# Nine tiles of a hybrid mixer block, each unrolled and attending to its own number of key tiles

## The edit

Each of the nine tiles is written out on every engine, with its own number of history key tiles: 4 for tile 0, n - 1 for tile n. Blocks of scores are at most 512 wide, the last one as wide as is needed; semaphores count single blocks. Tile 1 has no history. Clearing kh on GpSimd and its reset on VectorE go. The second block is not touched by the diff.

```diff
-            SHORT, LONG = NPAST, NT
-            assert SHORT < NT - 1
+
+
+            HIST = lambda n: n - 1 if n else NPAST
+            HB = lambda n: (HIST(n) + 3) // 4
+            HIST_BEFORE = lambda n: sum(FH * HB(m) for m in range(n))
+            KEYS_BEFORE = lambda n: sum(FH * (HB(m) + 1) for m in range(n))
+            KEY_BANK = lambda n, h, c: 5 + h % 3 if HB(n) == 0 else 6 - c if HB(n) == 1 else 5 + (c + 1) % 3
...
-                with sp.Fori(0, NT - 1) as t:
-                    rows = bass.ds(t * P, P)
-                    stores(t + 1, P, o["kp"][rows, :], o["vp"][rows, :], o["fp"][rows, :], xmid[rows, :], a["x_prompt"][rows, :], a["x_prompt"][bass.ds(t * P + P, P), :])
-                rows = slice(SEQ - P, SEQ)
-                stores(NT, P, o["kp"][rows, :], o["vp"][rows, :], o["fp"][rows, :], xmid[rows, :], a["x_prompt"][rows, :], None)
+                for t in range(NT):
+                    rows = slice(t * P, t * P + P)
+                    stores(t + 1, P, o["kp"][rows, :], o["vp"][rows, :], o["fp"][rows, :], xmid[rows, :], a["x_prompt"][rows, :], a["x_prompt"][t * P + P:t * P + 2 * P, :] if t < NT - 1 else None)
...
-                pool.memset(kh[:, :, :], 0.0).then_inc(sem("kh_clear"), 1)
...
-                    prev(pe, sem("pT_exp"), n * 24)
+                    prev(pe, sem("pT_exp"), KEYS_BEFORE(n))
...
-                        pe.wait_ge(sem("hist_reset"), 1)
...
-                        for c in range(HT // 4):
-                            i = h * (HT // 4) + c
+                        for c in range(HB(n)):
+                            i = h * HB(n) + c
+                            w = min(512, HT * P - 512 * c)
                             if i >= 2:
-                                pe.wait_ge(sem("hist_max"), n * 8 + (i - 1) * (8 // (4 * (HT // 4))))
-                            pe.matmul(bank[6 + i % 2][0:T, :], qT[0:AUG, h, 0:T], kh[0:AUG, h, 512 * c:512 * c + 512], start=True, stop=True)\
-                                .then_inc(sem("hist_scores"), 8 // HT)
+                                pe.wait_ge(sem("hist_max"), HIST_BEFORE(n) + i - 1)
+                            pe.matmul(bank[6 + i % 2][0:T, 0:w], qT[0:AUG, h, 0:T], kh[0:AUG, h, 512 * c:512 * c + w], start=True, stop=True)\
+                                .then_inc(sem("hist_scores"), 1)
...
-                    HB = HT // 4
-
                     def by_key(h):
-                        for c in range(HB + 1):
-                            i = h * (HB + 1) + c
-                            bk = 5 + (c + 1) % 3 if HB == 2 else (5, 6)[c == 0]
-                            if h:
-                                pe.wait_ge(sem("pT_exp"), n * 24 + (i - HB) * (24 // (4 * (HB + 1))))
-                            if c < HB:
-                                for j in range(4):
+                        for c in range(HB(n) + 1):
+                            i = h * (HB(n) + 1) + c
+                            bk = KEY_BANK(n, h, c)
+                            if h and HB(n):
+                                pe.wait_ge(sem("pT_exp"), KEYS_BEFORE(n) + i - HB(n))
+                            elif h == 3:
+                                pe.wait_ge(sem("pT_exp"), KEYS_BEFORE(n) + 1)
+                            if c < HB(n):
+                                for j in range(min(4, HT - 4 * c)):
                                     mm = pe.matmul(bank[bk][:, j * P:j * P + T], kh[0:AUG, h, (4 * c + j) * P:(4 * c + j + 1) * P], qT[0:AUG, h, 0:T],
                                                    start=True, stop=True)
                             else:
                                 pe.matmul(bank[bk][0:T, 0:T], kc[0:AUG, h, 0:T], qT[0:AUG, h, 0:T], start=True, stop=False)
                                 mm = pe.matmul(bank[bk][0:T, 0:T], maskq[0:T, 0:T], ident[0:T, 0:T], start=False, stop=True)
-                            mm.then_inc(sem("key_scores"), 24 // (4 * (HB + 1)))
+                            mm.then_inc(sem("key_scores"), 1)
...
-                        pe.wait_ge(sem("pT_exp"), n * 24 + 6 * (h + 1))
+                        pe.wait_ge(sem("pT_exp"), KEYS_BEFORE(n) + (HB(n) + 1) * (h + 1))
                         probs, own = ((pT, pT[:, 8, :]), (pT2, pown))[h % 2]
                         for j in range(HT):
                             pe.matmul(bank[2][0:T, h * 65:h * 65 + 65], probs[:, j, 0:T], vh[:, j, h, :], start=(j == 0), stop=False)
-                        pe.matmul(bank[2][0:T, h * 65:h * 65 + 65], own[0:T, 0:T], vt[0:T, h, :], start=False, stop=True).then_inc(sem("pv"), 1)
+                        pe.matmul(bank[2][0:T, h * 65:h * 65 + 65], own[0:T, 0:T], vt[0:T, h, :], start=(HT == 0), stop=True).then_inc(sem("pv"), 1)
...
-                tile(0, NPAST)
-                with pe.Fori(0, SHORT) as t:
-                    tile(t + 1, SHORT)
-                with pe.Fori(SHORT, NT - 1) as t:
-                    tile(t + 1, LONG)
-                tile(NT, LONG, last=True)
+                for n in range(NT + 1):
+                    tile(n)
...
-                            if c < HB:
-                                ins = act.activation((pT, pT2)[h % 2][:, 4 * c:4 * c + 4, 0:T], bank[bk][:, :].rearrange("p (j n) -> p j n", j=4)[:, :, 0:T], ACT.Exp)
+                            if c < HB(n):
+                                w = min(4, HT - 4 * c)
+                                ins = act.activation((pT, pT2)[h % 2][:, 4 * c:4 * c + w, 0:T], bank[bk][:, :].rearrange("p (j n) -> p j n", j=4)[:, 0:w, 0:T], ACT.Exp)
                             else:
                                 ins = act.activation((pT[0:T, 8, 0:T], pown[0:T, 0:T])[h % 2], bank[bk][0:T, 0:T], ACT.Exp)
-                            ins.then_inc(sem("pT_exp"), per)
+                            ins.then_inc(sem("pT_exp"), 1)
...
-                    if keep_at is not None:
+                    if 0 < n < NT:
                         act.wait_ge(sem("pv"), n * 4 + 4)
-                        act.activation(kh[0:AUG, :, bass.ds(keep_at * P, P)], kc[0:AUG, :, :], ACT.Copy)
-                        act.activation(vh[:, bass.ds(keep_at, 1), :, :].rearrange("p a h d -> p (a h d)"), vt[:, :, :].rearrange("p h d -> p (h d)"), ACT.Copy).then_inc(sem("hist_kept"), 1)
+                        act.activation(kh[0:AUG, :, (n - 1) * P:n * P], kc[0:AUG, :, :], ACT.Copy)
+                        act.activation(vh[:, n - 1, :, :].rearrange("p h d -> p (h d)"), vt[:, :, :].rearrange("p h d -> p (h d)"), ACT.Copy).then_inc(sem("hist_kept"), 1)
...
-                        for c in range(HT // 4):
-                            i = h * (HT // 4) + c
-                            inc = 8 // HT
-                            dve.wait_ge(sem("hist_scores"), n * 8 + (i + 1) * inc)
-                            dve.tensor_reduce(mh[0:T, h, c + 1:c + 2], bank[6 + i % 2][0:T, :], X, ALU.max).then_inc(sem("hist_max"), inc)
-                    dve.wait_ge(sem("hist_max"), n * 8 + 8)
-                    then(dve.tensor_reduce(mx[0:T, :], mh[0:T, :, 0:1 + HT // 4], X, ALU.max))
+                        for c in range(HB(n)):
+                            i = h * HB(n) + c
+                            w = min(512, HT * P - 512 * c)
+                            dve.wait_ge(sem("hist_scores"), HIST_BEFORE(n) + i + 1)
+                            dve.tensor_reduce(mh[0:T, h, c + 1:c + 2], bank[6 + i % 2][0:T, 0:w], X, ALU.max).then_inc(sem("hist_max"), 1)
+                    prev(dve, sem("hist_max"), HIST_BEFORE(n + 1))
+                    then(dve.tensor_reduce(mx[0:T, :], mh[0:T, :, 0:1 + HB(n)], X, ALU.max))
...
-                dve.memset(fcar[:, :], 0.0)
-                dve.wait_ge(sem("pT_exp"), 24)
-                dve.memset(kh[64:65, :, :], GONE).then_inc(sem("hist_reset"), 1)
-                dve.wait_ge(sem("hist_reset"), 1)
-                start = then.n
-                for tiles, HT in (((0, SHORT), SHORT), ((SHORT, NT - 1), LONG)):
-                    with dve.Fori(*tiles) as t:
-                        then.loop(t, per, start)
-                        tile(t + 1, HT)
-                then.base, then.n = 0, start + per * (NT - 1)
-                tile(NT, LONG, last=True)
+                then(dve.memset(fcar[:, :], 0.0))
+                for n in range(1, NT + 1):
+                    tile(n)
```

More of the change, by code:

```diff
@@ L320, in _, with tile @@
                     mm.then_inc(sem("past_turned"), 1)
-                def tile(n, HT, last=False):
-                    T = T_OF(n)
+                def tile(n):
+                    T, HT, last = T_OF(n), HIST(n), n == NT
                     pe.wait_ge(sem("hT_dve"), n + 1)
@@ L502, in _, with tile @@
                     act.wait_ge(sem("past_turned"), j + 1)
-                    if j == 0:
-                        act.wait_ge(sem("kh_clear"), 1)
                     act.activation(kh[0:AUG, :, j * P:(j + 1) * P], bank[6][0:AUG, :].rearrange("p (h n) -> p h n", h=FH), ACT.Copy).then_inc(sem("past_kept"), 1)
```

(24 more changed lines are left out.)

## The program it belongs to

```python
def fox_block(q, k, v, Fq, Fk, qpos, kpos):
    s = einsum('bqhd,bkhd->bhqk', q, k) * FOX_HEAD_DIM ** -0.5
    s = s + (Fq[..., :, None] - Fk[..., None, :])        # cumulated log gates
    s = where(kpos[None, :] <= qpos[:, None], s, -inf)    # causal
    return einsum('bhqk,bkhd->bqhd', softmax(s), v)
# trunk_layer:
x = x + g1 * (concat[ssd(h), fox(h), chunk_mlp(h)] @ w_out)
x = x + g2 * peer(h2)      # 8 heads x 16 experts a token, rows gathered from a table
```

## Baseline

| | |
|---|---|
| median of three runs | 3894.31 us (3892.48 to 3895.02) |
| the profiled execution's own time | 3893.3 us |
| its span | 3891.6 us |
| mean granted TensorE clock | 0.965 |
| TensorE busy, whole span | 3200.9 us (82%) |
| VectorE, ScalarE, GpSimd busy | 2134.9, 1125.9, 1419.1 us |
| TensorE busy from 606 to 693 us | 84.39 of 87 us, clock 0.96 |
| first matmul of the second block | at 949.86 us |

### Profiler output for the unedited kernel

One profiled execution on the slowest core, in us unless ns is written; L12 is line 12 of the kernel. 1 busy time (PEld: TensorE's weight loads), 2 busy tenths in 40 slices (PEclk: granted clock), 3 DMA queues, 4 the chain that ended last, 5 costly groups with the idle time before them and its releaser, 6 DMA issues.

```text
span 3891.6 us, 30579 instructions
## 1 busy us (share of the span) xinstructions
PE 3200.9 (82%) x9335; PEld 1509.3 (39%) x9335; DVE 2134.9 (55%) x4835; ACT 1125.9 (29%) x3428; POOL 1419.1 (36%) x1112
## 2 busy tenths in 40 slices
PE   8899999998787977887797787779779777877776
PEld 1566666666422422332242233233224223322222
DVE  0343333433467576567557656755765675675444
ACT  1123222233323222322322332332223223232222
POOL 0000000000135355445445545544553554455553
PEclk9789999999799999999999999999999999999999
DMA  8400010002289999999999999999999999999998
GB/s 280 162 19 19 19 35 19 19 14 113 113 326 419 378 422 421 408 387 422 417 378 421 422 393 404 421 418 378 421 421 366 419 421 415 374 421 421 421 422 357
DMA packets 195498, 1218.85 MB, mean 313 GB/s; under 512 B 34785, under 2 KB 35745, under 8 KB 54817
## 3 DMA queue, kind: packets, MB, share of 16 engines
q0 software_dynamic: 156672, 1140.92, 71.6%
q1 hardware_dynamic: 38688, 76.34, 5.6%
HBM read 1205.68 MB, written 11.50 MB: 313 GB/s over the span
## 4 chain that ended last, share of the span: by engine, by line
DMA 36%; PE 20%; issue 7%; DVE 5%; ACT 5%; POOL 3%; POOLq 0%; PEldq 0%; ACTq 0%
DMA shared<-in_uv,eidx_even 19%; DMA shared<-in_uv,eidx_odd 16%; PE bank L952 12%; PE bank L940 6%; DVE shared L1167 4%; POOL shared L914 3%; ACT wt L1030 1%; ACT dg L1034 1%; DMA x_even<-xmid 1%; PE bank L963 1%; DMA x_odd<-xmid 1%; ACT ge L1027 1%; PE bank L922 0%; ACT L1027 0%; ACT L1000 0%
## 5 line engine op out<-in xcount | busy, mean ns | idle before, releaser
L952 PE MATMUL bank<-shared,dg 128*128 128x512 f32 (+1 forms) x4352 | 2023.1, 610 | 604.6 <-ACT dg L1034 604.5
L952 PEld LDWEIGHTS bank<-shared,dg 128*128 128x128 f32 (+1 forms) x4352 | 789.2, 189 | 1822.7 <-ACT dg L1034 946.9
L914 POOL DMA_INDIRECT shared<-in_uv,eidx_even x576 | 743.7, 1291 | 848.3 <-PE bank L952 649.4
L1167 DVE CUSTOM_DVE_ANT_0 shared<-shared,h_even 128x1024 f32<-128x1024 f32 x576 | 704.4, 1225 | 572.7 <-DMA shared<-in_uv,eidx_even 571.4
L914 POOL DMA_INDIRECT shared<-in_uv,eidx_odd x512 | 666.3, 1301 | 660.1 <-PE bank L952 578.6
L1167 DVE CUSTOM_DVE_ANT_0 shared<-shared,h_odd 128x1024 f32<-128x1024 f32 x512 | 626.9, 1224 | 482.9 <-DMA shared<-in_uv,eidx_odd 482.1
L1027 ACT ACTIVATE ge<-dots 128x2 f32<-128x2 f32 x544 | 110.0, 202 | 1662.3 <-DVE dots L1167 1662.1
L1034 ACT ACTIVATE dg<-ident,wt 128x128 f32<-128x128 f32 x1024 | 355.3, 394 | 16.7
L906 POOL IOTA iota<- 128x16 f32 x1 | 0.1, 144 | 939.9 <-POOLq L116 939.9
L940 PE MATMUL bank<-wk,h2T 128*128 128x512 f32 x576 | 257.9, 593 | 0.0
L343 PE MATMUL bank<-shared,hT 128*128 128x512 f32 (+3 forms) x576 | 221.1, 545 | 0.0
(11 more groups left out here) (272 smaller groups left out, 2123.6 us busy)
## 6 DMA issues: line engine op xcount, KB each, us to landing
wout<-in_w_ada SPq DMA_DIRECT2D x12, 2048.0 KB, 8.1
shared<-in_w_in SPq DMA_DIRECT2D x1, 10288.0 KB, 33.6
shared<-in_uv,eidx_even POOLq DMA_INDIRECT x576, 12.1
shared<-in_uv,eidx_odd POOLq DMA_INDIRECT x512, 12.1
wout<-in_w_out SPq DMA_DIRECT2D x1, 4096.0 KB, 28.8
xn<-in_x_prompt SPq DMA_DIRECT2D x8, 512.0 KB, 4.7
xt<-in_x_prompt SPq DMA_DIRECT2D x8, 512.0 KB, 4.0
xmid<-mix SPq DMA_DIRECT2D x8, 512.0 KB, 2.9
```

The source lines that it names most:

```text
L914: pool.indirect_dma_start(ring[:, k % RING, :], None, a["uv"], bass.IndirectOffsetOnAxis(flat(eidxs[n % 2][:, :, :])[:, k:k + 1], 0)).then ...
L952: mm = pe.matmul(bank[SUM_BANK(n) + c][0:T, :], dg[:, k % RING, 0:T], ring[:, k % RING, DM + 512 * c:DM + 512 * c + 512], start=(k == 0), ...
L1167: ins = dve.tensor_tensor_reduce(ring[:, sl, 0:DM], ring[:, sl, 0:DM], h2s[n % 2][:, :], 1.0, 0.0, ALU.mult, ALU.add, dots[:, k:k + 1])
```

## Expected

TensorE was taken to bound the first block, with the gather stage passing the saving on. Twenty key tiles at 1.75 us gave 35 us, plus 2 us: 3894.3 - 37 = 3857 us, 8 times in 10 between 3842 and 3874.

## Timing with the edit

New time over old: 0.9884, so faster.

| | before | after |
|---|---|---|
| median | 3894.10 us (3892.48 to 3895.02, 4 runs) | 3848.38 us (3845.03 to 3853.63, 4 runs) |
| ratio | | 0.9884, 95% interval 0.9867 to 0.9901 |
| span of the profiled execution | 3891.6 us | 3851.9 us |
| TensorE busy | 3200.9 us | 3145.4 us |
| the prompt tiles: from tile 1's own-score maximum to the first matmul of the second block | 674.78 us | 630.02 us |

The kernel is 45.7 us (1.2%) faster by the medians. In the two profiled executions the prompt tiles gave 44.8 us. The profiled execution of after was the slowest of its four; its tile 0 ended 3.6 us later than in the trace of before and its second block took 1.5 us longer, which is why the spans differ by 39.7 us only.

A forecast was written before the change was run, and what follows sets the result against it.

The forecast's parts named there:

- TensorE sets the end of the first block: TensorE works nearly all the time between 260 and 950 us; the gather stage starts only when this block has ended.
- 20 of 48 history key tiles fall away: Tiles 1 to 8 met 4, 4, 4, 4, 8, 8, 8, 8 history key tiles, 48; now 0 to 7, 28.
- The saving passes through the second block whole: The gather stage behind the first block keeps its indices and work, so the saving reaches the total time whole.
- 1.75 us a key tile: Prompt tiles: short ones 85.3 us, long ones 92.3 us, so four key tiles cost 7.0 us; twenty save 35 us.
- The forecast's 3.07 us: TensorE's scores and weighing took 147.4 us for 48 key tiles, 3.07 us each; twenty fewer would be 61 us.
- ScalarE runs the norms between the third head and the fourth: Before the last head's exponentials TensorE waits 3.28 us for ScalarE's norms; work taken there only lengthens this wait.
- VectorE's chain holds tile 1, which gives less: Tile 1 was expected to save less than the other cut tiles, as VectorE's chain then holds it.
- 2 us more for tiles that lose one or two: Tiles cut by one or two stay clear of the wait longer and give more each; 2 us added, tile 1 included.
- the row that VectorE no longer resets: VectorE's reset of a row sits beside TensorE's projections; its removal was priced at nothing.
- The risk named: Longer waits stretch the halved pace over 14 us more of eight tiles, 7 us lost each: 3913 us; slower: 0.02.

## Afterwards

### Why the prediction was right, and which of its terms were not

The forecast was 3857 us (3842 to 3874); 3848.4 us was measured. It said that TensorE sets the end of the first block, that 20 of 48 history key tiles fall away at 1.75 us each, 35 us in all, that 2 us come on top, and that the gather stage lets the saving through. The range held although a term of 10 us, the unrolling, was left out of the sum; the rate held, in part by luck. The main cause of the gain is the key tiles: with everything unrolled but the old counts kept, the prompt tiles took 664.8 us; with the own counts they took 630.0 us, 34.8 us less, or 1.74 us a key tile. By whole times it is the difference between a ratio to before of 0.9976 and one of 0.9884, about 36 us, give or take 8. The rest of the gain, 10.0 us, is the unrolling, which the forecast had not priced.

**The saving passes through the second block whole: right.** The second block took 2941.7 us before and 2943.3 us after.

**1.75 us a key tile: right in size, though not for all the reasons given.** It was read from the kernel before, as a quarter of the difference between a tile with 8 and one with 4 key tiles. TensorE's work is 2.62 us a key tile: in the unrolled kernel with the norms' logarithm taken out of ScalarE's work, TensorE was busy for 75.90 us in a tile with 4 key tiles and for 86.37 us in one with 8, both at the full clock. The forecast's 3.07 us was a sum over groups of matmuls. Little of its excess is the half clock, as the same groups came to 143.4 us, 2.99 us a key tile, in that kernel. Neighbouring matmuls of different groups overlap, and a sum over groups counts that time twice: in the tile of 75.90 us, all groups of TensorE add up to 83.8 us. Between old and own counts, both unrolled, TensorE's busy time fell by 50.5 us and its idle time rose by 15.7 us, which leaves 34.8. The largest waits of TensorE in tiles 1 to 7 of the unrolled kernel with the old counts (us in total, times, longest; L433 weighs the values and waits for the last head's exponentials, pown):

```profile
PE bank L433 <- ACT pown L559: 14.5, 7, 3.0
PE bank L383 <- ACT kc L540: 5.5, 7, 0.8
PE bank L422 <- ACT qT L544: 4.8, 7, 0.7
```

and of after, over the same tiles (L431 is the same weighing, L432 the one of tile 1, L393 the scores for the maximum):

```profile
PE bank L431 <- ACT pown L555: 19.7, 6, 4.7
PE bank L381 <- ACT kc L536: 5.5, 7, 0.8
PE bank L393 <- DVE mh L723: 5.2, 9, 1.0
PE bank L432 <- ACT pown L555: 5.2, 1, 5.2
```

The wait for the last head's exponentials grew from 14.5 to 24.9 us (19.7 + 5.2, the second being tile 1's). It is what the forecast described: ScalarE runs the norms between the third head and the fourth, and matmuls taken from that stretch turn into waiting. The wait for VectorE's maximum, 5.2 us in all and 1.8 us in the loops of before, was not foreseen. The largest part of it, 2.1 us, is tile 6's. With 5 key tiles the second block of scores is 128 wide and soon done, and TensorE needs the bank of the first, 512 wide, that VectorE is still reading. In tile 6 of after:

```profile
679.99 0.89 DVE L723 TENSOR_REDUCE mh<-bank 128x1 f32<-128x512 f32 x2 [0.33 <-PE bank L393]
680.73 0.30 PEld L393 LDWEIGHTS bank<-kh,qT 97*128 97x128 f32 x2 [1.17 <-DVE mh L723]
680.74 1.35 PE L393 MATMUL bank<-kh,qT 97*128 97x512 f32 x4 [0.98 <-DVE mh L723]
```

So the rate is TensorE's work less the waits that take its place, and nothing ensured that it would be the same for the key tiles that go as for those between a short and a long tile. Tile by tile, unrolled with the old counts against after, a key tile gave between 1.2 us (tile 2) and 2.2 us (tile 3). Without the logarithm the same way of reading fails: the tiles with 8 and with 4 key tiles differ by 9.78 us there, 2.45 us a key tile, and twenty gave 34.2 us, 1.71 us each.

**VectorE's chain holds tile 1, which gives less: wrong engine, and it gave no less.** TensorE waits 5.16 us for ScalarE in tile 1 of after, and 1.1 us for VectorE. From the third head's exponential on, ScalarE has no gap until the fourth's:

```profile
286.17 0.62 ACT L561 ACTIVATE xde<-xdt 128x512 f32<-128x512 f32 x1
...
286.91 1.06 ACT L566 ACTIVATE mix<-xn 128x1024 f32<-128x1024 f32 x1
...
288.08 1.28 ACT L569 ACT_TABLE_LOAD   x1
...
290.06 1.28 ACT L571 ACT_TABLE_LOAD   x1
...
291.66 0.26 ACT L555 ACTIVATE pown<-bank 128x128 f32<-128x128 f32 x1
```

Tile 1 gave 7.2 us for four key tiles, 1.8 us each.

**2 us more for tiles that lose one or two: not borne out.** Against the unrolled kernel with the old counts, tiles 3, 4, 7 and 8 gave 4.3, 1.6, 3.0 and 2.1 us for six key tiles, 1.85 us each, 0.6 us in all above the rate.

**Unrolling: the term that failed, by being left out.** The forecast priced the row that VectorE no longer resets at nothing, which fits (tile 0's maximum to tile 1's took 87.4 us before, 87.2 us unrolled with the reset, 88.1 us after), and said nothing of the loops. Unrolled with all of the old work, the kernel took 0.9976 of before (0.9966 to 0.9985), 10.0 us less, in the tiles as in the whole. About 3.4 us are shorter waits of TensorE: in the loops a few steps of VectorE and ScalarE start 0.09 to 0.20 us behind the end of the step before, unrolled 0.01 to 0.03 us, and some of them stand on TensorE's path. Its wait for the last head's exponentials in a short tile was 3.28 us in the loop and 3.02 us unrolled. The other 6.7 us are TensorE's busy time with the same matmuls, which follows the clock. In the loops all four short tiles ran at a mean granted clock of 0.94 and took 85.3 us; unrolled, the same work ran at 0.96 to 0.98 and took 82.1 to 83.8 us. Not all of this is owed to the shorter wait: with the loops kept and tile 0 made a little longer, the wait was the same 3.3 us and the four tiles took 83.7, 84.3, 85.0 and 85.2 us, and TensorE's busy time over the prompt tiles fell by 3.1 of the 6.7 us. Nor is unrolled code free of the slower pace: tile 5 of after, with the same 379 matmul records and the waits of the unrolled kernel, ran at 0.94 and took 84.6 us. So the clock's part depends on where a tile falls in time, and not on the unrolling alone; how much of it unrolled code keeps is not shown. The Trainium skill, "TensorE: Matmul & The Clock Gate", Part 1, What's actually happening, states that the clock gate runs freely and does not start anew with the kernel, so that the moment of a change depends on where the work lands. By that rule like tiles would differ in time; the traces of unrolled code agree, with 82.08 to 83.77 us for one and the same work, while the four tiles in the loop of before took 85.30 to 85.33 us.

No cost of the loop's branch shows on TensorE. At the edge between tiles 2 and 3 of before, the projections begin as the last output projection ends, at 388.75 + 14.72 = 403.47 us:

```profile
388.75 14.72 PE L457 MATMUL bank<-wout,pT 128*128 128x512 f32 x32
403.31 10.88 PE L334 MATMUL bank<-hT,shared 128*128 128x128 f32 x96
```

The Trainium skill, "Runtime: NRT & Kernel Launch", Instruction fetch mechanics, states that a taken branch can stall an engine until its instructions are fetched; no such stall shows in this row.

**The risk named, that longer waits stretch the half clock by 7 us in each tile, did not come.** At four key tiles TensorE's busy time was 79.81 us in tile 5 of after (clock 0.94) and 77.30 to 79.00 us in the unrolled kernel with old counts, so the half clock took back about 1.5 us there. Over tiles 1 to 7, TensorE's busy time with the own counts lay 16.1 us above that of the same kernel without the logarithm; with the old counts, both unrolled, the difference was 19.6 us. The lower clock took no more than with the old counts.

What stays open: of the 10 us of the unrolling, the split between waits and clock comes from one profiled execution of each kernel, and how the clock's part varies from one execution to the next was not measured apart. Why only some steps in a loop start later is not shown either.

### What to carry to other kernels

Where two parts of a kernel differ only in how much of the work to be removed they do, their difference prices that work with its waits; here it gave 1.75 us against 1.74 measured, where a sum over groups of matmuls said 3.07. It is no rule: what is removed from other parts can turn into new waits, and in the kernel without the logarithm the same reading gave 2.45 us against 1.71 measured. When a change also turns loops into straight code, price that for itself: look for the same steps on the critical engines inside a loop and outside of it, and compare the gaps before them. A few microseconds a tile can hang on where the tile falls against the clock, so a tile's time should be read beside its granted clock.

### What the runs showed of the hardware

- In a loop, some waits cost about 0.1 us more than outside it: VectorE's steps L737 and L741 began 0.14 and 0.12 us behind the end of the step before in tile 5, and 0.03 us in tile 8, which is in no loop. Other waits in the same loop, with values that also come from the counter, left 0.03 to 0.04 us as outside.
- The same 379 TensorE instructions of a tile with four key tiles had a busy time of 75.9 us at a mean granted clock of 1.00, 77.3 at 0.98, 78.4 to 79.0 at 0.96 and 79.7 to 80.0 at 0.94. In the unrolled kernel with the old counts, a wait of 0.8 us for the last head in the long tiles went with a mean clock of 0.96; without the norms' logarithm, and without that wait, it was 1.00.
- A switch of ScalarE's function took 1.28 us, with the next function 0.01 to 0.02 us behind it.
- Two banks in turn with score blocks of unlike width (512 and 128) made TensorE wait 0.56 to 0.98 us for VectorE's reading of the wide one, three times in tile 6.
